# Transposing the input before its norm, with the root put in behind the first products

**Profiler page.** How to read it: one execution, slowest core, us unless ns; L and a number is a source line. 1 busy time by engine, 2 the same in 40 slices (tenths; PEclk the granted TensorE clock), 3 DMA queues, 4 the chain that set the end, 5 groups by cost and what they waited for, 6 DMA issues and landing times.

```text
span 559.4 us, 6840 instructions
## 1 busy us (share of the span) xinstructions
PE 534.9 (96%) x2743; PEld 455.8 (81%) x2743; DVE 421.2 (75%) x452; ACT 348.6 (62%) x369; POOL 32.9 (6%) x66
## 2 busy tenths in 40 slices
PE   2999999999999999999999999999999999999992
PEld 1999898888888888877888888888888888888881
DVE  3884577856555656588898879889788988898865
ACT  5643745854543444385677776777677776777743
POOL 5432000000000000021000000000000000000003
PEclk9999999999999999999999999999999999999996
DMA  8976654453445555483999987999879999799201
GB/s 295 378 261 216 194 193 151 154 162 137 151 150 171 205 174 203 152 337 146 337 343 381 365 308 295 380 365 377 315 300 361 376 377 324 288 358 383 86 1 78
DMA packets 34836, 143.04 MB, mean 256 GB/s; under 512 B 2840, under 2 KB 4944, under 8 KB 22384
## 3 DMA queue, kind: packets, MB, share of 16 engines
q1 hardware_dynamic: 33840, 141.30, 70.4%
q0 software_dynamic: 672, 1.24, 0.7%
q10 hardware_dynamic: 288, 0.00, 0.0%
HBM read 141.49 MB, written 1.05 MB: 255 GB/s over the span
## 4 chain that ended last, share of the span: by engine, by line
PE 93%; DVE 2%; DMA 1%; ACT 1%; POOL 1%; issue 0%; SPq 0%; POOLq 0%; DVEq 0%
PE ps L1219 83%; PE ps L1496 2%; DMA raw<-in_w_in 1%; PE ps L1554 1%; PE ps L1544 1%; PE ps L1279 1%; PE ps L1301 1%; PE ps L1390 1%; POOL x2g L543 1%; PE ps L1331 1%; ACT w_hi L558 1%; PE ps L1291 0%; DVE w_lo L799 0%; PE ps L1324 0%; PE ps L1453 0%
## 5 line engine op out<-in xcount | busy, mean ns | idle before, releaser
L799 DVE TENSOR_TENSOR w_lo<-raw,w_hi 128x2048 fp32r<-128x2048 f32 (+2 forms) x99 | 221.8, 2243 | 71.8 <-ACT w_hi L558 69.8
L558 ACT ACTIVATE w_hi<-raw 128x2048 fp32r<-128x2048 f32 (+2 forms) x99 | 185.4, 1877 | 88.3 <-PE ps L1219 87.3
L1219 PE MATMUL ps<-w_hi,xg_hi 128*128 128x512 f32 x192 | 77.1, 402 | 1.0 <-DVE xg_lo L1060 1.0
L1219 PE MATMUL ps<-w_hi,xg_lo 128*128 128x512 f32 x192 | 75.2, 392 | 0.0
L1219 PE MATMUL ps<-w_lo,xg_hi 128*128 128x512 f32 x192 | 74.9, 390 | 0.0
L1219 PE MATMUL ps<-w_hi,hT_hi 128*128 128x512 f32 (+2 forms) x192 | 73.9, 385 | 0.7 <-DVE hT_lo L840 0.7
L1219 PE MATMUL ps<-w_hi,hT_lo 128*128 128x512 f32 (+2 forms) x192 | 72.6, 378 | 0.0
L1219 PE MATMUL ps<-w_lo,hT_hi 128*128 128x512 f32 (+2 forms) x192 | 72.4, 377 | 0.0
L1219 PEld LDWEIGHTS ps<-w_hi,xg_hi 128*128 128x128 f32 x192 | 36.3, 189 | 8.1 <-issue 1.2
L1219 PEld LDWEIGHTS ps<-w_hi,xg_lo 128*128 128x128 f32 x192 | 36.1, 188 | 7.8
L1219 PEld LDWEIGHTS ps<-w_hi,hT_hi 128*128 128x128 f32 x192 | 36.1, 188 | 7.0 <-DVE hT_lo L840 0.9
(11 more groups left out here) (269 smaller groups left out, 910.6 us busy)
## 6 DMA issues: line engine op xcount, KB each, us to landing
raw<-in_w_gate_up SPq DMA_DIRECT2D x52, 1024.0 KB, 4.9
raw<-in_w_in SPq DMA_DIRECT2D x22, 1024.0 KB, 5.3
raw<-in_w_down SPq DMA_DIRECT2D x20, 1024.0 KB, 5.4
raw_more<-in_w_gate_up SPq DMA_DIRECT2D x12, 1024.0 KB, 4.8
raw_more<-in_w_down SPq DMA_DIRECT2D x12, 1024.0 KB, 5.4
raw<-in_w_o SPq DMA_DIRECT2D x4, 1024.0 KB, 5.0
raw<-in_w_c_out SPq DMA_DIRECT2D x2, 1024.0 KB, 4.8
raw<-in_w_b_out SPq DMA_DIRECT2D x2, 1024.0 KB, 4.8
```

The source lines that it names most:

```text
L558: act.activation(dst, src, ACT.Copy).then_inc(hi_ready, 1)
L799: dve.tensor_tensor(dst, src, hi, ALU.subtract).then_inc(lo_ready, 1)
L1219: ins = pe.matmul(dst, a, b, start=first and i == 0, stop=last and i == 2, skip_group_check=True)
```

**Starting point.**

| what | value |
|---|---|
| median of 3 runs | 560.79 us |
| time of the profiled execution | 561.16 us |
| its span in the trace | 559.4 us |
| TensorE busy | 534.9 us (96%) |
| VectorE busy | 421.2 us (75%) |
| ScalarE busy | 348.6 us (62%) |
| granted TensorE clock, mean | 0.992 |
| bytes moved, mean rate | 143.04 MB, 256 GB/s |

**Task.**

```python
def rmsnorm(x, g):
    xf = x.astype(jnp.float32)
    y = xf * lax.rsqrt(jnp.mean(xf * xf, axis=-1, keepdims=True) + EPS)
    return (y * g.astype(jnp.float32)).astype(x.dtype)
...
h = rmsnorm(x, norm_mix[l])
(c_q, c_kv, k_r, sg_u, sg_v, cb, cc, ch, ga, gb, gc) = split_cols(h @ w_in[l], IN_SIZES)
y_a = mla_branch(c_q, c_kv, k_r, cos, sin, q_norm[l], w_q_up[l], kv_norm[l], w_kv_up[l]) @ w_a_out[l]
y_b = spatial_gating_branch(sg_u, sg_v, sg_norm[l], w_s[l], b_s[l]) @ w_b_out[l]
y_c = short_conv_branch(cb, cc, ch, conv_w[l]) @ w_c_out[l]
merged = jax.nn.sigmoid(ga) * y_a + jax.nn.sigmoid(gb) * y_b + jax.nn.sigmoid(gc) * y_c
```

**Patch.**

- x is transposed as it lands, without its root. The gain g_mix is applied as the transposed blocks are read from PSUM, on ScalarE for the high part and on VectorE for the low part; h_f is gone.
- The first half of w_in is loaded, split and multiplied in two pieces, which alternate with the tiles of x in the queue.
- Halves 0 to 3 are taken q, kv, q, kv in place of q, q, kv, kv.
- The root is worked out while the first products run and is put in behind them: in the norms of c_q and c_kv (root_square, and r times r0), in k_r, in the scale of both gelus and of the tanh, and in the convolution by a row of roots spread over the partitions (two matmuls of 128x128, two multiplications of 128x1024).
- The gain is loaded from ScalarE's queue; the small loads on GpSimd's queue no longer stand behind the root; the positions are issued later.

```diff
--- before.py
+++ after.py
@@ -63,7 +63,8 @@
 PAD, PAD_MIX, PAD_E = 168, 96, 168
 
 
-H_CQ, H_CKV, H_CB, H_CC, H_QUP, H_KVUP, H_CH, H_SGV, H_SGU = 0, 2, 4, 6, 8, 10, 11, 13, 15
+H_CQ, H_CKV, H_CB, H_CC, H_QUP, H_KVUP, H_CH, H_SGV, H_SGU = 0, 1, 4, 6, 8, 10, 11, 13, 15
+H_CQ_SUMMED = H_CQ + 3
 H_GATE = 17
 H_WO = H_GATE + 18
 N_MIX = H_WO + 4
@@ -128,6 +129,8 @@
         w_rt = sb("w_rt", [P, KD, NR])
         rt_raw = sb("rt_raw", [P, KD, NG])
         neg_half = sb("neg_half", [P, T])
+        half_root = sb("half_root", [P, T])
+        root_square = sb("root_square", [P, T])
 
 
         sb("to_a_kilobyte", [P, PAD])
@@ -160,6 +163,9 @@
         q9 = sb("q9", [P, T, HEADS + 1, QK], F32, early)
         kk = sb("kk", [P, T, HEADS, QK], F32, early)
 
+        tile_rows = pr[:, 0:T, 0, 0:P]
+        root_row = pT[:, 0, 0:2, :].rearrange("p a b -> p (a b)").unsqueeze(1)
+        mean_row = pT[:, 0, 2:4, :].rearrange("p a b -> p (a b)").unsqueeze(1)
         rt = cn[:].rearrange("p t n -> p (t n)")[:, 0:4 * T * (HEADS + 1) * R2]\
             .rearrange("p (i t h n) -> p i t h n", i=4, t=T, n=R2)
         early.close()
...
@@ -351,7 +359,7 @@
         for h0, c0, n in ((H_CQ, C_Q, QR), (H_CKV, C_KV, KVR + ROPE), (H_CB, C_CB, CW), (H_CC, C_CC, CW),
                           (H_CH, C_CH, CW), (H_SGV, C_SGV, SG), (H_SGU, C_SGU, SG)):
             for j in range(2):
-                halves[h0 + j] = (win_d[:, 4 * j:4 * j + 4, c0:c0 + n], 4, n)
+                halves[h0 + (2 * j if h0 < H_CB else j)] = (win_d[:, 4 * j:4 * j + 4, c0:c0 + n], 4, n)
         halves[H_QUP] = (qup_d[:, 0:2, :], 2, HEADS * QK)
         halves[H_QUP + 1] = (qup_d[:, 2:3, :], 1, HEADS * QK)
         halves[H_KVUP] = (kvup_d[:, :, :], 2, HEADS * (NOPE + VH))
@@ -424,7 +432,9 @@
         def _(sp):
             for t in range(T):
                 sp.dma_start(xs[:, t, :], x_d[:, t, :]).then_inc(x_in[t], 16)
-            for n in range(N_MIX):
+                sp.dma_start(half_view(raw, RAW, 0)[:, 2 * t:2 * t + 2, :], halves[0][0][:, 2 * t:2 * t + 2, :])\
+                    .then_inc(raw_landed[0] if t else first_blocks_in, 16)
+            for n in range(1, N_MIX):
                 if n >= RAW:
                     sp.wait_ge(lo_ready, n - RAW + 1)
                 sp.dma_start(half_view(raw, RAW, n), halves[n][0]).then_inc(raw_landed[n % RAW], 16)
@@ -468,7 +478,6 @@
                 ins.then_inc(pool_chain, 1)
                 pool.wait_ge(pool_chain, count[0])
 
-            pool.dma_start(g_mix[:], norm_mix[0].rearrange("(p k) -> p k", k=KD)).then_inc(mix_gain_in, 16)
             for i in range(R2):
                 last = pool.memset(inv_f[:, i:i + 1], float(np.float32(10000.0 ** (-2 * i / ROPE))))
             last.then_inc(inv_ready, 1)
@@ -496,7 +505,6 @@
                 pool.tensor_tensor(stat[:, norm, 2, :], stat[:, norm, 1, :], neg_half[:], ALU.pow)\
                     .then_inc(root_ready, 1)
 
-            root(0)
             for dst, src in small:
                 pool.dma_start(dst, src).then_inc(small_in, 16)
             then(pool.memset(mask[:], 1.0))
@@ -507,6 +515,7 @@
             then(pool.affine_select(mask[:], mask[:], [[1, P]], ALU.is_gt, 0.0, base=0, channel_multiplier=-1))
             pool.tensor_copy(before[:], mask[:])
             pool.memset(z_sb[:, :, 0:TAPS - 1], 0.0).then_inc(zpad_ready, 1)
+            root(0)
             root(1)
             root(2)
 
@@ -560,21 +569,31 @@
             def squares(norm, t, src, junk):
                 act.activation(junk, src, ACT.Square, accum_out=stat[:, norm, 0, t:t + 1]).then_inc(ssq_ready, 1)
 
+            act.dma_start(g_mix[:], norm_mix[0].rearrange("(p k) -> p k", k=KD)).then_inc(mix_gain_in, 16)
+
+            def turned_x_hi(b):
+                t, k0 = b % T, 4 * (b // T)
+                act.wait_ge(h_turned, b + 1)
+                for k in range(4):
+                    act.activation(hT_hi[:, k0 + k, P * t:P * t + P], ps[:, 4 + b, P * k:P * k + P], ACT.Copy,
+                                   scale=g_mix[:, k0 + k:k0 + k + 1]).then_inc(hThi_ready, 1)
+
+            def first_split_hi(j):
+                act.wait_ge(raw_landed[0] if j else first_blocks_in, 16)
+                act.activation(split_half(0)[0][:, 2 * j:2 * j + 2, :], raw_half(0)[:, 2 * j:2 * j + 2, :], ACT.Copy)\
+                    .then_inc(hi_ready if j else first_blocks_hi, 1)
+
+            act.wait_ge(mix_gain_in, 16)
+            turned_x_hi(0)
+            first_split_hi(0)
+            turned_x_hi(1)
+            first_split_hi(1)
+            split_hi(1)
+            turned_x_hi(2)
+            turned_x_hi(3)
             for t in range(T):
                 act.dma_start(pos_i[:, t:t + 1], positions[0, P * t:P * t + P].rearrange("(p a) -> p a", a=1))\
                    .then_inc(pos_in, 16)
-            for t in range(T):
-                act.wait_ge(x_in[t], 16)
-                squares(0, t, xs[:, t, :], h_f[:, 4 * t:4 * t + 4, :].rearrange("p a b -> p (a b)"))
-            split_hi(0)
-            act.wait_ge(r0_ready, 1)
-            act.activation(xn[:, 1, :], xs[:, 1, :], ACT.Copy, scale=stat[:, 0, 2, 1:2]).then_inc(xn1_ready, 1)
-            split_hi(1)
-            for b in range(2 * T):
-                t, k = b % T, 4 * (b // T)
-                v = slice(P * t, P * t + P)
-                act.wait_ge(hf_ready, b + 1)
-                act.activation(hT_hi[:, k:k + 4, v], h_f[:, k:k + 4, v], ACT.Copy).then_inc(hThi_ready, 1)
 
             def attention_exp(u):
                 t, pair = divmod(u, HEADS // 2)
@@ -605,11 +624,16 @@
                 if 0 <= n - H_ATT - 2 < UNITS:
                     attention_pT(n - H_ATT - 2)
                 split_hi(n + AHEAD)
-                if n == H_CQ + 1:
+                if n == 0:
+                    for t in range(T):
+                        act.wait_ge(x_in[t], 16)
+                        squares(0, t, xs[:, t, :], xn[:, t, :])
+                if n == 1:
                     act.wait_ge(ang_ready, 1)
                     act.activation(rot[:], ang[:, 0:2, :, :], ACT.Sin).then_inc(rot_ready, 1)
-                if n == H_CKV:
-                    act.wait_ge(half_used, H_CKV)
+                if n == H_CQ_SUMMED:
+                    act.wait_ge(half_used, H_CQ_SUMMED)
+                    act.wait_ge(ssq_ready, T)
                     for t in range(T):
                         squares(1, t, ps[:, t, 0:QR], xn[:, t, 0:QR])
                 if n == H_CB:
@@ -642,8 +666,10 @@
                         .then_inc(qT_ready, 1)
                 if n == H_SGU:
                     act.wait_ge(half_used, H_SGU)
-                    for t in range(T):
-                        act.activation(gv[:, t, :], ps[:, 2 + t, :], ACT.Gelu_apprx_tanh).then_inc(gv_ready, 1)
+                    act.wait_ge(r0_ready, 1)
+                    for t in range(T):
+                        act.activation(gv[:, t, :], ps[:, 2 + t, :], ACT.Gelu_apprx_tanh,
+                                       scale=stat[:, 0, 2, t:t + 1]).then_inc(gv_ready, 1)
                     act.wait_ge(gv_ready, T)
                     for t in range(T):
                         squares(3, t, gv[:, t, :], merged[:, t, 0:SG])
@@ -654,7 +680,8 @@
                 if n == H_GATE:
                     act.wait_ge(half_used, H_GATE)
                     for t in range(T):
-                        act.activation(gu_s[:, t, :], ps[:, t, :], ACT.Gelu_apprx_tanh).then_inc(gu_ready, 1)
+                        act.activation(gu_s[:, t, :], ps[:, t, :], ACT.Gelu_apprx_tanh,
+                                       scale=stat[:, 0, 2, t:t + 1]).then_inc(gu_ready, 1)
                 for b in (1, 2):
                     for t in range(T):
                         if n == H_GATE + 6 * b + t:
@@ -662,11 +689,13 @@
                 for c in range(6):
                     if n == H_GATE + 3 * c + 2:
                         act.wait_ge(half_used, H_GATE + 3 * c + 2)
+                        act.wait_ge(half_root_ready, 1)
                         act.wait_ge(gvn_ready if not c else merged_ready, T * max(c, 1))
                         if not c:
                             act.wait_ge(mixed_done, T)
                         for t in range(T):
-                            act.activation(gv[:, t, :], ps[:, 2 + t, :], ACT.Tanh, scale=0.5).then_inc(gate_ready, 1)
+                            act.activation(gv[:, t, :], ps[:, 2 + t, :], ACT.Tanh, scale=half_root[:, t:t + 1])\
+                                .then_inc(gate_ready, 1)
                 if n in (H_WO - 1, H_WO + 1):
                     for b in ((0, 1) if n < H_WO else (2, 3)):
                         t, k = b % 2, 4 * (b // 2)
@@ -806,6 +835,8 @@
 
             def mean_square(norm, width):
                 dve.wait_ge(ssq_ready, T * (norm + 1))
+                if norm in (1, 2):
+                    then(dve.tensor_tensor(stat[:, norm, 0, :], stat[:, norm, 0, :], root_square[:], ALU.mult))
```

(120 more changed lines are left out.)

**Outcome.** Change in run time: +1.6%.

The changed kernel took 570.01 us (median of 4 runs, 569.76 to 570.55). The kernel before, timed beside it, took 561.43 us (4 runs, 560.39 to 562.42). The ratio is 1.0157, with a 95% interval from 1.0138 to 1.0176: 8.6 us were lost where 3.0 us had been forecast as a gain. The profiled execution took 570.55 us; its span is 568.4 us against 559.4 us. (Two counts given above are off, and neither enters the argument: w_in has 6,304 columns, and the weights stream in as 135 halves, 39 before the experts and 96 of theirs.)

What follows compares the result with a forecast made beforehand. The prediction took TensorE to set the time, as the start plus its work: 4.7 us won at the start, less 1.2 us for VectorE's row and 0.5 us for the root matmuls, gave 3.0 us, so 557.8 us (556.4 to 559.7 us).

Steps and rivals of the forecast that it cites:

- The time is the start plus TensorE's work: Whole kernel: TensorE sets the time, waiting less than 2.5 us in all after its products begin at 15.53 us.
- The rival: Start and behind the convolution: small loads and VectorE's row take all 4.7 us and more; 562.5 us; slower by over 0.3%: 0.06.
- VectorE's row: Splits of halves 2 to 4: angles, root and spreading make half 4's low part 1 to 1.5 us late; 1.2 us deducted.
- GpSimd's small loads: Start, in the rival: they run while x and the first pieces land, with transfers already saturated; no size of their own.
- The start: Up to the end of the first half: products from near 9.5 us, half done near 15.0 instead of 19.7 us; 4.7 us won.
- the sum: Whole kernel: 4.7 - 1.2 - 0.5 = 3.0 us gained, which stays because nothing later waits on the transfers.
- The row of roots: Two matmuls on TensorE for the row of roots: they add some 0.5 us.
- the multiplications in the convolution: Convolution, VectorE: two of 1.2 us each, counted as nothing because VectorE idles 13.2 us before its splits there.

**Why the prediction was wrong.**

The prediction said 557.8 us, faster by 3.0 us. It was slower by 8.6 us, and outside the range.

**The main cause is a shift of 64 bytes, which the prediction did not see.** The change declares two tensors of 128x2 between the split weights (w_hi, w_lo) and nearly all that they are multiplied with (hT, cT, bT, xg, hidT), and leaves the filler behind them as it was. Of two operands of a product one moved by 64 bytes and the other did not. Each half of 24 products of 512 columns then takes 5.60 us instead of 5.46 us, on TensorE, which is busy 96% of the span. Three runs show it. With the filler cut by 16 words and all else of the change left in, the kernel took 561.7 us instead of 570.0 us. With the two tensors declared and never used, the kernel before took 570.43 us instead of 560.5 us. With 64 bytes put in ahead of both operands, it took 562.7 us, no difference that its interval (0.9995 to 1.0027) can tell.

**"The time is the start plus TensorE's work" was the step that failed.** It was sound as far as waits go: behind its first product TensorE waits 3.2 us in all, against 1.5 us in the kernel before. But it took the work as a constant because the instructions are the same, and the pace of the products alone cost 8.2 us. The added declarations stood in the diff, beside a filler whose name said that places had been chosen; they were read as bookkeeping. The rival, that VectorE's row and GpSimd's small loads would take 4.7 us and more and leave 562.5 us, had nothing of the 8.3 us either. For the rest it was near: with the tensors in their places the change took 561.7 us, its lead was gone, and VectorE's row had a part in that. What the small loads cost was not tried.

**The start: the lead was there and is given back in full.** The prediction had the first piece ready near 9.5 us and the first half done at 15.0 us, 4.7 us sooner. The first product came at 10.36 us, since ScalarE loads an activation table for 1.28 us (at 5.76 us) between the first transposes and their high part. Before, that table was loaded at 1.72 us, while x was on its way. The half was done at 18.10 us and not at 15.0 us. Its first 12 products ran in two bursts of 2.29 and 1.92 us where six at full pace take 1.0 us, and two batches of transposes, 0.85 and 0.74 us, now stand between them. Before, the second half began at 19.98 us, so the lead was 1.9 us and not 4.7 us. (Half of the stretch from 15.53 to 24.22 us is 19.9 us, where the sum had 19.7 us.) One trace stands for each kernel, and starts differ: ScalarE took the first half of w_in at 9.61 us in the trace of the kernel before, and at 8.93 and 9.14 us in the two traces of it with tensors moved, so leads read from these traces are good to some 0.7 us.

**VectorE's row was priced too low.** The prediction gave back 1 to 1.5 us there, from a lead of 4.7 us. The low part of half 4 was reckoned 1 to 1.5 us late against a TensorE that came 3 us too early in the sum. Two waits of 0.6 and 0.9 us were measured, at 26.21 and 30.55 us, and by then the lead was nil: 30.55 us against 30.6 us. (With the tensors in their places it was 29.62 us, a lead of 1.0 us, which went at the row of roots: 44.21 us against 44.17 us.) Behind it lay the positions, which the change asks for late: 5.5 us from issue to landing, with the transfers saturated (their mean busy share reads 1.06 there), and 1.6 us in which VectorE waited. With them loaded at the start, and the tensors in their places, the turn to half 4 came 1.1 us earlier and the kernel took 560.57 us. Beyond that VectorE's row as a whole decides, counted from the landing of half 1: with TensorE kept busy from the start, so that its products ran at the full pace from the fourth on, the turn stayed at 28.71 us and the time at 561.06 us; with the root's work moved one half down, the wait at half 4 went and one of 1.0 us came up at the row of roots, time 560.86 us. Half 1 itself was taken by ScalarE at 13.7 to 14.3 us in these three traces, where the kernel before had it without a wait at 12.04 us; which of the loads issued at the start holds it up was not tried.

**The row of roots** was put at 0.5 us. In the changed kernel 0.8 us go there (the products behind it begin at 44.95 us against 44.17 us), because TensorE also waits while VectorE copies the row and squares it, 0.43 and 0.42 us. Near enough in kind, low in size.

**That the multiplications in the convolution cost nothing** held: 1.2 us each, with VectorE idle for 11.8 us before its splits in that stretch.

The sum, from the two traces: 0.0 us at half 4, 0.8 us at the row of roots, 3.2 us more from there to the first expert product (215.4 us against 212.3 us) and 5.1 us more from there to the end, 9.0 us of span. The last two terms, 8.2 us, are the pace of the products. With the tensors in their places the stretch from the row of roots to the end took 515.2 us, as it does in the kernel before.

**What to carry to other kernels.**

Where TensorE is busy to the last tenth, read every declaration in a diff as a move of all that is declared behind it, keep the fillers in step, and compare the duration of one and the same product in both traces before looking for waits: 5 ns on a product of 390 ns was nearly the whole result. The cheap test is to leave the change in and put the places back, or to leave the kernel alone and move the places. And work taken off the path to the first product is worth only what the engine that feeds the next ones can follow; here VectorE's row of work took the lead back, and moving one piece down that row did not change it.

**What the runs showed of the hardware.**

- The pace of a product depends on how its two operands lie to each other. With 128x128 standing and 512 columns moving, 24 products take 5.46 us or 5.60 us, by 64 bytes of difference in place. Moving both by 64 bytes leaves it at 5.46 us. Only this one step was tried, so what distances are good, and what in the memory makes it so, stays open.
- It has a sign. In the products by channel, where the weights stand and 256 columns of hT move, the shifted kernels were a little faster: a median of 279 ns against 283 ns, in the changed kernel and in the kernel before with its tensors moved alike, and 96 such products took 11.57 us in the changed kernel against 11.77 us with its tensors put back. The Trainium skill, in "SBUF — State Buffer", section "A bandwidth-pool intuition that's wrong (but worth ruling out)", gives the load of the standing operand a second, independent read port. By that alone the place of one operand against the other would not matter; the runs show that it does, by 2.5%, and the measurement decides.
- The first products run at about half pace though the granted clock of the stretch reads 1.00. Products of 384 columns came 0.32 us apart, which is 384 columns at 1.2 GHz; later ones came 0.17 us apart, the level of 2.4 GHz. Ahead of them TensorE had done 8 transposes, with two idle stretches of 1.4 and 2.2 us. With 19 more transposes in those gaps only the first three products were slow, against seven in the trace with the positions early and twelve in that of the changed kernel; these are single executions, and the next point says how they differ. The Trainium skill, in "TensorE: Matmul & The Clock Gate", section "What's actually happening", has 1.2 GHz as the state of an idle array that activity lifts, and the two paces agree with it.
- That state differs between executions of the same start. The kernel before began its products fast in its own profile (15.53 us, half 4 at 30.6 us); with 64 bytes ahead of all it began them slowly and took 17.1 us for the stretch that had taken 15.1 us. The line of the timeline:

```profile
15.06 0.69 PE L1220 MATMUL ps<-w_hi,hT_hi 128*128 128x384 f32 x1 [0.52 <-DVE hT_lo L841]
```

 These 2.0 us are near the step of 1.7 us between the two groups of times of the kernel before; that they are its cause was not shown, and the one profiled execution with a granted clock of 0.50 near 250 us lost 1.6 us there.
